# The tokens of a core's own two chunks are turned on the chip, and its first tables are made in SBUF

**Trace summary.** One profiled execution on the slowest core, in us unless ns is written; L12 is line 12 of the kernel. 1 busy time (PEld: TensorE's weight loads), 2 busy tenths in 40 slices (PEclk: granted clock), 3 DMA queues, 4 the chain that ended last, 5 costly groups with the idle time before them and its releaser, 6 DMA issues.

```text
span 3132.9 us, 56336 instructions; the slowest of 8 cores (3109.9 to 3132.9 us)
## 1 busy us (share of the span) xinstructions
PE 2892.3 (92%) x19732; PEld 1446.5 (46%) x20096; DVE 1319.9 (42%) x2434; ACT 1360.8 (43%) x1771; POOL 224.6 (7%) x307
## 2 busy tenths in 40 slices
PE   2169699999999999999999999989999999999998
PEld 1024345545555554555555555544444444444443
DVE  4146655555555547534343434365303121212216
ACT  1014566666666665666666666663100000000013
POOL 1000000000101021101010101010000000000000
PEclk9579899999999999999999999999999999999999
DMA  9753247667777680343131313334672726353534
GB/s 197 156 110 91 55 119 145 129 122 128 148 123 140 107 146 23 75 92 75 38 75 38 75 38 65 72 100 140 123 123 37 120 42 108 54 99 63 94 95 161
DMA packets 71720, 308.73 MB, mean 99 GB/s; under 512 B 17440, under 2 KB 17568, under 8 KB 49824
## 3 DMA queue, kind: packets, MB, share of 16 engines
q0 software_dynamic: 31104, 165.95, 33.5%
q1 hardware_dynamic: 40352, 139.17, 15.2%
HBM read 447.92 MB, written 23.10 MB: 150 GB/s over the span
## 4 chain that ended last, share of the span: by engine, by line
PE 86%; DMA 4%; DVE 4%; issue 3%; ACT 1%; POOL 0%; another core or an unknown queue 0%; SPq 0%; DVEq 0%; ACTq 0%; POOLq 0%
PE ps L501 19%; PE ps L352 16%; PE ps L379 13%; PE ps L376 13%; PE ps L520 10%; PE ps L337 8%; DMA r_s<-sm 2%; PE ps L298 2%; PE ps L465 2%; PE ps L460 2%; DMA rows<-x_rows 1%; PE ps L382 1%; DMA oacc<-pos 1%; ACT L594 0%
## 5 line engine op out<-in xcount | busy, mean ns | idle before, releaser
L603 ACT ACTIVATE eb<-ps 128x1024 bf16<-128x1024 f32 x1024 | 990.9, 1022 | 292.9 <-PE ps L337 278.1
L850 DVE TENSOR_TENSOR oacc<-ps,oacc 128x387 f32<-128x387 f32 x720 | 326.7, 510 | 653.6 <-PE ps L352 645.2
L352 PEld LDWEIGHTS ps<-kvb,eb 128*128 128x128 bf16 x8192 | 468.9, 98 | 235.4 <-issue 234.0
L352 PE MATMUL ps<-kvb,eb 128*128 128x129 bf16 x8192 | 562.0, 222 | 15.6 <-DVE oacc L850 7.0
L337 PE MATMUL ps<-qt,kvb 64*128 64x512 bf16 x2048 | 314.0, 383 | 15.7 <-ACT eb L603 13.2
L684 ACT ACTIVATE sgt<-ps 128x512 f32<-128x512 f32 x44 | 26.3, 597 | 495.5 <-PE ps L501 495.5
L379 PE MATMUL ps<-wk,xc 128*128 128x512 bf16 x962 | 228.0, 379 | 3.3
L376 PE MATMUL ps<-xc,rows 128*128 128x512 bf16 x961 | 227.8, 379 | 3.3
L379 PE MATMUL ps<-wv,xc 128*128 128x512 bf16 x900 | 216.7, 383 | 3.3 <-issue 0.2
L376 PE MATMUL ps<-xc,wk 128*128 128x512 bf16 x900 | 215.7, 381 | 3.5 <-issue 0.4
L550 ACT ACTIVATE krope<-ps 128x512 f32<-128x512 f32 x144 | 85.8, 597 | 239.2 <-PE ps L376 124.3
(11 more groups left out here) (211 smaller groups left out, 2915.6 us busy)
## 6 DMA issues: line engine op xcount, KB each, us to landing
xc<-x_t POOLq DMA_DIRECT2D x128, 512.0 KB, 10.4
rows<-x_rows SPq DMA_DIRECT2D x64, 1024.0 KB, 7.4
oacc<-w_down POOLq DMA_DIRECT2D x8, 2048.0 KB, 25.5
tabr<-w_gu POOLq DMA_DIRECT2D x15, 1024.0 KB, 10.5
krope<-w_gu POOLq DMA_DIRECT2D x15, 1024.0 KB, 10.1
eb<-w_gu POOLq DMA_DIRECT2D x14, 1024.0 KB, 10.2
stage<-cos_s SPq DMA_DIRECT2D x64, 128.0 KB, 5.4
stage<-sin_s SPq DMA_DIRECT2D x64, 128.0 KB, 6.0
```

The source lines that it names most:

```text
L352: ins = e.matmul(ps[:, b, c:c + 129], eb[:, B % 2, i, a * 128:(a + 1) * 128], vb[:, s % 2, 2 * half + i, h, 0:129], start=first and a % 3 ...
L603: e.activation(eb[:, B % 2, i, :], ps[:, 2 * i:2 * i + 2, :].rearrange("p a b -> p (a b)"), AF.Exp, scale=0.125).then_inc(s_ex, 1)
L850: e.tensor_tensor(dst, ps[:, 4 + i, 0:w], dst, ALU.add).then_inc(s_oa, 1)
```

**Starting point.**

- time, median of 3: 3121.62 us (3118.74 lowest)
- profiled execution: 3134.74 us, span 3132.9 us
- TensorE, VectorE, ScalarE, GpSimd busy: 92%, 42%, 43%, 7%
- moved by transfers: 308.73 MB, mean 99 GB/s
- first exponential of attention starts: 356.41 us

**Task.**

```python
h = rmsnorm(x, pre_mix_g)
q, k, v, gu, gv = split(h @ w_in, [1024, 2048, 3072, 4096])
q, k = rope(q, cos, sin), rope(k, cos, sin)          # 16 heads of 64
attn = subnorm(softmax(q1 k1) v - lam * softmax(q2 k2) v) * (1 - lambda_init)
u, w = gelu(gu), layernorm(gelu(gv))
gmlp = u * (w_s @ w + b_s)                            # chunks of 128 tokens, 8 groups
x = x + rmsnorm(concat(attn, gmlp) @ w_out, post_mix_g)
f = (silu(h2 @ w_gate) * (h2 @ w_up)) @ w_down        # h2 = rmsnorm(x, pre_ffn_g), 5632 wide
out = x + rmsnorm(f, post_ffn_g)
```

**Modification.** The 1024 own tokens are read once, as eight row tiles of 128 tokens. ScalarE squares and sums each tile, VectorE casts it to bf16, TensorE transposes it in 16 blocks, and ScalarE and VectorE each copy half of the blocks from PSUM into `xc0` or `xc1`. The RMS factors of the own tokens are split into three bf16 parts and spread over the partitions by small matmuls with the identity, and the rotation tables of the own tokens are made by sines in SBUF, with the signs in the constants. The tables of all tokens are made in two halves, stored with 32 rows of frequencies instead of 64, and read back with nine transfers for a chunk instead of five. Chunk 0 is projected values first, then keys, then queries; the queries of chunk 1 come behind the gMLP's value columns, and the first exponentials no longer wait for the last gMLP product.

```diff
-        return {"K": i, "V": 4 + i, "Q": 8 + 4 * qc + i}[kind]
+        return {"V": i, "K": 4 + i, "Q": 8 + 4 * qc + i}[kind]
...
-    cos_s = dt("cos_s", [64, S], F32).ap()
-    sin_s = dt("sin_s", [64, S], F32).ap()
+    cos_s = dt("cos_s", [32, S], F32).ap()
+    sin_s = dt("sin_s", [2, 32, S], F32).ap()
...
+        def own_turn(t):
+
+            e.wait_ge(s_cast, t + 1)
+            for half in range(2):
+                if t == 4:
+                    e.wait_ge(s_pe, 7 + half)
+                if t:
+                    e.wait_ge(s_xe1 if half else s_xe0, t)
+                for j in range(8):
+                    k = half * 8 + j
+                    ins = e.transpose(psbf(6 + half)[:, j * 128:(j + 1) * 128], xcast[t % 2][:, k * 128:(k + 1) * 128], identb[:])
+                ins.then_inc(s_tr, 1)
+
+        def r_rows(n):
+
+            e.wait_ge(s_rhl, n + 1)
+            e.wait_ge(s_pe, 8 * n + 1)
+            for t in range(4):
+                for part in range(3):
+                    ins = e.matmul(ps[:, 0, t * 128:(t + 1) * 128], rhl[n][:, part, t:t + 1].broadcast_to([128, 128]), identb[:],
+                                   start=part == 0, stop=part == 2)
+            ins.then_inc(s_rbc, 1)
...
-        start_keys()
+        e.wait_ge(s_const, 32)
+        for t in range(4):
+            own_turn(t)
         start_values()
-        start_queries(0)
-        start_queries(1)
+        start_keys(0, 8)
+        r_rows(0)
+        start_keys(8, 16)
+        for h in range(4):
+            start_queries(0, h)
+        for t in range(4, 8):
+            own_turn(t)
+        r_rows(1)
...
+        start_queries(1, 0)
         spatial(NT - 2)
+        start_queries(1, 1)
+        start_queries(1, 2)
         spatial(NT - 1)
+        start_queries(1, 3)
         e.wait_ge(s_gv, 16)
+        scores(0)
...
+        own_square(0)
+        own_square(1)
+        half_slices(0)
+        own_square(2)
+        half_slices(1)
+        own_square(3)
+        half_slices(2)
+        half_slices(3)
+        e.wait_ge(s_const, 32)
+        e.wait_ge(s_oang, 1)
+        e.activation(own_cos, tabA[1], AF.Sin, scale=-1.0, bias=hpi).then_inc(s_osin, 1)
+        e.wait_ge(s_oang, 2)
+        e.activation(own_sin, tabA[0], AF.Sin, scale=sgn, bias=sgn_hpi).then_inc(s_osin, 1)
+        r_cols(0)
         e.wait_ge(s_lamd, 2)
         e.activation(lamexp, lamdot, AF.Exp).then_inc(s_lame, 1)
-        e.wait_ge(s_tang, 1)
-        e.activation(tnum, tnum, AF.Sin, scale=-1.0, bias=hpi).then_inc(s_tsin, 1)
-        e.wait_ge(s_tang, 2)
-        e.activation(tsin, ang, AF.Sin, bias=nhpi).then_inc(s_tsin, 1)
-        e.activation(tabw[:, 0, :], ang, AF.Sin, scale=-1.0, bias=hpi).then_inc(s_tsin, 1)
-        r_cols(0)
-        for h in range(4):
-            evict_raw("K", 0, h, h)
         for t in range(4):
-            evict_values(0, t, 4 + t)
+            evict_values(0, t, t)
+        r_rows_out(0)
+        table_sines(0, tabA)
+        evict_raw("K", 0, 0, 4)
+        evict_raw("K", 0, 1, 5)
+        evict_raw("K", 0, 2, 6)
+        evict_raw("K", 0, 3, 7)
+        own_square(4)
+        own_square(5)
+        evict_raw("Q", 0, 0, 0)
+        half_slices(4)
+        evict_raw("Q", 0, 1, 1)
+        own_square(6)
+        half_slices(5)
+        evict_raw("Q", 0, 2, 2)
+        own_square(7)
+        half_slices(6)
+        evict_raw("Q", 0, 3, 3)
+        half_slices(7)
         r_cols(1)
-        for qc in range(2):
-            for h in range(4):
-                evict_raw("Q", 0, h, 4 * qc + h, qc)
+        r_rows_out(1)
...
+            if G == 7:
+                table_sines(1, tabB)
...
-        e.wait_ge(s_gy, 16)
+        for h in range(4):
+            evict_raw("Q", 0, h, 6 + h % 2, 1)
+        e.wait_ge(s_vln, NT)
...
+        def own_cast(t):
+            e.wait_ge(s_own[t], 16)
+            if t >= 2:
+                e.wait_ge(s_tr, 2 * t - 2)
+            e.tensor_copy(xcast[t % 2], xrow[t]).then_inc(s_cast, 1)
+
+        def odd_slices(t):
+            e.wait_ge(s_tr, 2 * t + 2)
+            if t == 4:
+                e.wait_ge(s_cast, 4)
+                e.wait_ge(s_oq0, 4)
+            dst = xbuf[t // 4][:, 8:16, (t % 4) * 128:(t % 4 + 1) * 128]
+            e.tensor_copy(dst, psbf(7).rearrange("p (k t) -> p k t", t=128)).then_inc(s_xe1, 1)
+
+        def r_parts(n):
+
+            e.wait_ge(s_r, n + 1)
+            r, rest = rcol[:, 4 * n:4 * n + 4], rrest[:, 4 * n:4 * n + 4]
+            e.wait_ge(s_rpc, rpc.up(e.tensor_copy(rhl[n][:, 0, 0:4], r)))
+            e.wait_ge(s_rpc, rpc.up(e.tensor_tensor(rest, r, rhl[n][:, 0, 0:4], ALU.subtract)))
+            e.wait_ge(s_rpc, rpc.up(e.tensor_copy(rhl[n][:, 1, 0:4], rest)))
+            e.tensor_tensor(rhl[n][:, 2, 0:4], rest, rhl[n][:, 1, 0:4], ALU.subtract).then_inc(s_rhl, 1)
...
+        own_cast(0)
+        own_cast(1)
+        odd_slices(0)
+        for j in range(3):
+            own_angle(j)
+        own_cast(2)
+        odd_slices(1)
+        for j in range(3, 6):
+            own_angle(j)
+        own_cast(3)
+        odd_slices(2)
+        odd_slices(3)
+        for j in range(6, 11):
+            own_angle(j)
+        lam_dots()
+        for j in range(4):
+            for k in range(4 * j, 4 * j + 4):
+                gain(wv, k, s_wv[j], 16, s_wvg)
+            if j == 1:
+                r_parts(0)
+            first_angle(2 * j)
+            first_angle(2 * j + 1)
         for j in range(4):
             for k in range(4 * j, 4 * j + 4):
                 gain(wk, k, s_wk[j], 16, s_wkg)
-            if 1 <= j < 3:
-                row_ssq(0, 2 * j - 2)
-                row_ssq(0, 2 * j - 1)
-        for k in range(KC):
-            gain(wv, k, s_wv[k // 4], 16, s_wvg)
-        for h in range(4):
-            rope("K", 0, h)
-        for t in range(4):
-            row_ssq(1, t)
-        for k in range(KC):
-            gain(wq, k, s_wq[k // 4], 16, s_wqg)
-        for qc in range(2):
-            for h in range(4):
-                rope("Q", 0, h, qc)
-        slots = [slotA, slotB, wq, slotA]
+            if j < 3:
+                first_angle(8 + j)
+        for j in range(4):
+            for k in range(4 * j, 4 * j + 4):
+                gain(wq, k, s_wq[j], 16, s_wqg)
+            rope("K", 0, j)
+        own_cast(4)
+        own_cast(5)
+        rope("Q", 0, 0)
+        odd_slices(4)
+        own_cast(6)
+        rope("Q", 0, 1)
+        odd_slices(5)
+        own_cast(7)
+        rope("Q", 0, 2)
+        odd_slices(6)
+        rope("Q", 0, 3)
+        odd_slices(7)
+        r_parts(1)
...
+            if G < 4:
+                row_ssq(2, G)
+            if G < 6:
+                second_angle(2 * G)
+            if G < 5:
+                second_angle(2 * G + 1)
+            if G == 4:
                 for k in range(KC):
-                    gain(slots[a], k, s_gw[a], 16, s_gwg[a])
-            if G in (7, 11):
-                for t in range(2):
-                    row_ssq(2, (G - 7) // 2 + t)
+                    gain(slotB, k, s_gw[1], 16, s_gwg[1])
+            if G == 11:
+                for k in range(KC):
+                    gain(rows_w, k, s_gw[3], 16, s_gwg[3])
+            if G == 13:
+                for k in range(KC):
+                    gain(slotA, k, s_gw[2], 16, s_gwg[2])
...
+        rope("Q", 0, 0, 1)
         gmlp_out(NT - 2)
+        rope("Q", 0, 1, 1)
         gmlp_out(NT - 1)
+        rope("Q", 0, 2, 1)
+        rope("Q", 0, 3, 1)
...
+        e.wait_ge(s_own[1], 16)
         for j in range(4):
             piece(wv, win_d[4], j).then_inc(s_wv[j], 16)
         for j in range(4):
+            piece(wk, win_d[2], j).then_inc(s_wk[j], 16)
+        for j in range(4):
             piece(wq, win_d[0], j).then_inc(s_wq[j], 16)
-        for j in range(4):
-            piece(xc1, xT_d[1], j).then_inc(s_xp[1][j], 16)
+        slot(slotA, win_d[6]).then_inc(s_gw[0], 16)
...
+            if n < 2:
+                e.wait_ge(s_osin, 2)
+                e.wait_ge(s_rbe, n + 1)
+                cos, sin, r = own_cos[:, n * 512:(n + 1) * 512], own_sin[:, n * 512:(n + 1) * 512], rown[n]
+            else:
+                e.wait_ge(s_stg, 144 * (n - 1))
+                e.wait_ge(s_rp, 8 if n == 2 else rope_no("Q", 16, 3) + 1 if n == 18 else rope_no("K", n - 2, 3) + 1)
                 e.wait_ge(s_tb, n - 1)
-            e.tensor_tensor(tabr[:, b, 0, :], stage[:, 0, :], r, ALU.mult).then_inc(s_tbc, 1)
+                cos, sin, r = stage[:, 0, :], stage[:, 1, :], stage[:, 2, :]
+            e.tensor_tensor(tabr[:, b, 0, :], cos, r, ALU.mult).then_inc(s_tbc, 1)
             e.wait_ge(s_tbc, n + 1)
-            e.tensor_tensor(tabr[:, b, 1, :], stage[:, 1, :], r, ALU.mult).then_inc(s_tb, 1)
+            e.tensor_tensor(tabr[:, b, 1, :], sin, r, ALU.mult).then_inc(s_tb, 1)
 
         tables(0)
-        e.wait_ge(s_tst, 32 * 16)
-        slot(slotA, win_d[6]).then_inc(s_gw[0], 16)
+        e.wait_ge(s_tst[0], 12 * 16)
```

(205 more changed lines are left out.)

149 lines of the change are left out of this document (68 added, 81 removed).

**Forecast.** Waiting, not work, bounds the part before attention: 173 us of TensorE waits less 50, 5 and a remainder of 5 saves 113, less 10 of new work, 103 to 110; predicted 3013 us, range 2990 to 3048.

**Outcome.** New time over old: 0.9822, so faster.

| | before | after |
|---|---|---|
| time, median | 3122.26 us | 3064.29 us |
| ratio, 95% interval | | 0.9822 (0.9809 to 0.9836) |
| profiled execution | 3134.74 us | 3066.36 us |
| span of the slowest core | 3132.9 us | 3064.8 us |
| first exponential, mean of eight cores | 353.5 us | 263.3 us |

The kernel is 1.8% faster, 58 us, outside my range of 2990 to 3048 us. The last two rows show the shape of the result: attention starts 90.2 us earlier, and the rest, which I had taken as unchanged, is 23.5 us longer. These two rows come from one profiled execution of each kernel, and that of the kernel before took 3134.74 us, 12 us more than its median; by the medians only 58 of the 90.2 us arrived, so the rest may well be some 32 us longer (an estimate). Ratios and profiled executions, here and further down, leave out the runs that a slower state of the chip disturbed.

A forecast was written before the change was run, and what follows sets the result against it.

The forecast's parts named there:

- From attention on the work is the same: From the first exponential to the end: the work was taken as unchanged, so all savings were placed before attention.
- The strongest way to the other side: Attention: nine staging transfers instead of five delay each chunk's rotation over 8 us; 30 chunks lose 240 us, about 3250 us; doubted.
- The stretch ahead of attention: Up to the first exponential: 113 us of TensorE's waits saved, less 10 us of new work, 103 to 110 us.
- the round trip of the factors: Between values and queries: RMS factors go through memory, queueing 45.53 us; removing this lets TensorE run on without its 80.6 us wait.
- TensorE's own time: Before the first exponential: about 182 us of work, plus an estimated 10 us for 128 transposes and 24 small matmuls.
- The bound by bytes: Up to the first gate: some 20 MB at 235 GB/s take 85 to 95 us, TensorE working some 45 us of that.
- 50 and 5: Up to and in the gates: about 50 us of transfer waiting stay; later rows and angles may hold the gates 5 us.
- The queries of chunk 1, laid over the layer norm's end: Layer norm's tail: the second queries fill TensorE's waits there, so most of the 20.2 us go.

**Why the prediction was wrong.**

**The main cause.** The forecast was 3013 us, 2990 to 3048; measured were 3064.29. The step that failed is "From attention on the work is the same", which put everything behind the first exponential at no change. Mean over the cores, attention started 90.2 us earlier (263.3 instead of 353.5 us) and everything behind it took 23.5 us longer (2791.0 instead of 2767.5), by the medians some 32 us (90.2 less the 58.0 that arrived, an estimate). The cause is the shape of the staging transfers, which bring the cosines, sines and factors of the next chunk on the chip. The new layout of the tables is read back with a source whose outer dimension is 2, and such transfers used about two of 16 engines. With nothing else in flight the nine transfers took 5 us more a chunk than the five before (14.0 instead of 9.3; nine plain ones 13.0), hidden behind some 50 us of attention. While the weights for the second visit of the chunks were loading, their shape stretched a staging to 56 us, the next one began late and was slow as well, and GpSimd, which waits for it, came late to a product that VectorE, ScalarE and in the end TensorE need. TensorE waited 20.6 to 33.9 us once, in step 15 of the 32 of attention. With the tables in the old layout and nine plain transfers in place of the nine, the wait was gone on all cores and the part behind the first exponential took 2759.6 us; with five plain ones 2758.4; a kernel on the same chip with the shaped transfers kept, and only two of its row tiles issued earlier, had the wait and 2789.1. The two with plain transfers took 0.9740 and 0.9733 of the time of the kernel before, where the changed kernel took 0.9822; of 3122.26 us that is some 3040 us (an estimate), inside the range. Most of what is then missing to 3013 lies ahead of attention.

The Trainium skill states the mechanism: in "DMA: Bandwidth & Descriptors", section "Rules for kernel authors", an outermost dimension of fewer than 16, such as a leading broadcast of c copies, confines a transfer to at most c engines. This case's traces agree: 32 small packets for eight shaped transfers and one plain, 144 for nine plain, 80 for five, and a DMA share of 0.14 of 16 engines when only staging was left.

**The strongest way to the other side** in the forecast named these nine transfers (over 8 us a chunk, 240 us over 30 chunks) and dismissed them, but priced them wrongly in two ways. It looked at their number, which costs nothing (with nine and with five plain transfers the part behind the first exponential is level within 1.2 us), and it spread the harm over 30 chunks, finding 50 us of slack in each. The slack was there in all steps but one. It should have been asked of the step with the most in flight, and of what stands behind the tables in GpSimd's order: with only the first four of GpSimd's products put ahead of the tables, the staging stayed as slow, the wait vanished and the profiled time was 3034.38 us, 0.9734 of the kernel before.

**The stretch ahead of attention** was forecast to shrink by 103 to 110 us; it shrank by 90.2. The mechanism held: the wait of 80.6 us between values and queries went with the round trip of the factors, and TensorE's waits fell from 173.0 to 67.5 us on the slowest core, where 60 had been forecast. TensorE's time between its waits was 200 us, not 192 (267.5 less 67.5). So two terms were mis-sized on the slowest cores: the waits fell by 105.5 us and not by 113, and TensorE's own time grew by 16.6 us (from 356.4 less 173.0, which is 183.4 and not 182) and not by 10. Part of that time ran at the lower level of the clock, 1.2 of 2.4 GHz: with the waits of the first transposes the granted clock was 0.58 from 20 to 30 us and 0.50 from 30 to 40, and the first sixteen value matmuls at 38.50 took 5.34 us, where sixteen of the same shape took 3.62 at a clock of 1.00.

**The bound by bytes** ahead of the gates was put too low, at 85 to 95 us for 20 MB and a rate of 235 GB/s. The gates began at 110 to 119 us, and up to 118 us the queues of the slowest core moved 24.39 MB, a fifth weight slot among them, at 207 GB/s. TensorE's waits up to the first gate came to 53.0 us, where 50 and 5 had been forecast, but its work between them to 64 us and not 45. Whether the bytes are the bound stays open. With the first two of the four later row tiles issued 40 us earlier the first gate stayed where it was (113.4 us against 114.4), but VectorE, busy with the query weights and the keys, cast these tiles no earlier (84.39 us instead of 83.66), and so the last two, which wait for that, were issued no earlier. The last tile took 19.36 us from 86.14 to its landing, and the gates stand behind it. From 100 to 110 us the DMA share was 0.90, from 110 to 117 us 0.41.

**The queries of chunk 1, laid over the layer norm's end,** were to take most of 20.2 us of waits. Of those, 14.5 us stayed. With the queries put back ahead of the gates attention started 7.8 us later, so a bit more than half of their 13.8 us was free, and the waits in the tail were 24.7 us in the mean of the cores instead of 14.3. The chain of the layer norm, 8.93 us a tile in both kernels, kept its pace, and the last query stood ahead of the first scores: its matmuls ran from 263.26, the last layer norm tile had been ready at 258.93, and the first exponential came at 267.5. That is 8.6 us behind the last tile, where the kernel before had 5.4 (351.0 to 356.4).

**What to carry to other kernels.**

Look at the outer dimension of a transfer's source and destination, and not only at its bytes and at the number of transfers: the small packets and the DMA share in a stretch where it is alone show how many engines carry it. Price a hidden transfer in the busiest stretch of the kernel, not in the mean one, and look at what stands behind it in the order of the engine that waits for it. Where a gain in one stage is measured, measure the rest apart as well; here a gain of 90 us and a loss of 24 to 32 us stood in one sum. And an experiment that issues a transfer earlier tests little if the instruction that uses it keeps its place: look first at what else that place hangs on.

**What the runs showed of the hardware that I had not expected.**

The transfers on about two engines also held the engine that issues them, while 12 pieces of weights and tokens from GpSimd's queue were in flight: SyncE's single issues took 7.01, 8.85, 8.63 and 7.11 us in that burst, 0.57 to 0.62 us in the quiet staging before it, and never over 2.2 us in the same burst with nine plain transfers. A staging moved only 0.8 MB, but in the burst it took 56 us from the weights' issue to the tables, instead of 20. The wait cost clock as well: it was granted at 0.50 from 1080 to 1110 us, while TensorE stood, and at 0.81 and 0.83 in the 20 us behind. The first sixteen matmuls took 5.38 us, sixteen of the same shape 7 us later 3.62.

Issuing the last store of the second tables 5 us earlier did not make it land earlier: on the slowest core it took 15.85 us instead of 11.00, and landed at 173.50 instead of 173.67. This is one pair of executions.
